# Eleven modulation slots of layer two weighed by GpSimd during the dense mixer

### What is the reference?

```python
def adaln_mods(cvec, w, b):
    m = jax.nn.silu(cvec) @ w + b
    return [t[:, None, :] for t in jnp.split(m, 6, axis=-1)]
...
for l in range(DEPTH):
    sh1, sc1, g1, sh2, sc2, g2 = adaln_mods(c, w_ada[l], b_ada[l])
    h = rmsnorm(xs, norm1_g[l]) * (1.0 + sc1) + sh1
    ...                                   # projection, mixers A, B and C
    xs = xs + g1 * merge_branches(h, oA, oB, oC, w_gate[l], w_branch[l], w_out[l])
    h2 = rmsnorm(xs, norm2_g[l]) * (1.0 + sc2) + sh2
    xs = xs + g2 * channel_mixer(h2, l, ...)   # layer one: dense SwiGLU, layer two: experts
```

### What was edited?

Eleven slots of layer two's modulation matrix leave TensorE's list: three in each of the last three attentions and two in GAP1. GpSimd loads them (two buffers) and, during the dense mixer, multiplies each of a slot's eight row blocks by the per-partition conditioning value and adds the eight blocks, for two vectors: 24 instructions a slot. TensorE then only sums over the partitions, with a column of ones, two slots at a time: after columns 4, 7 and 9 of the first unit (six slots) and 4, 6 and 8 of the second (five). One `ada_end` is added in the middle of a column of each unit. ScalarE's loop over the two units is unrolled.

```diff
-ADA_SLOTS = (8, 4, 8, 7, 6, 6)
-ADA_FROM = (0, 8, 12, 26, 36, 42, 20, 33)
-GAP1, GAP2 = 6, 7
-GAP_SLOTS = {GAP1: 6, GAP2: 3}
-ADA_ORDER = (1, 2, 3, GAP1, GAP2, 4, 5)
+ADA_SLOTS = (8, 4, 8, 4, 3, 3)
+ADA_FROM = (0, 8, 12, 24, 42, 45, 20, 39, 28, 34)
+GAP1, GAP2, UNIT1, UNIT2 = 6, 7, 8, 9
+GAP_SLOTS = {GAP1: 4, GAP2: 3}
+WEIGHED = {UNIT1: 6, UNIT2: 5}
+WEIGHED_AT = {UNIT1: (4, 7, 9), UNIT2: (4, 6, 8)}
+WEIGH_OPS = 24
+N_WEIGHED, N_PAIRS = sum(WEIGHED.values()), sum(len(x) for x in WEIGHED_AT.values())
+ADA_ORDER = (1, 2, 3, GAP1, UNIT1, UNIT2, GAP2, 4, 5)
 ADA_AT = [sum(ADA_SLOTS[:i]) for i in range(7)]
-assert ADA_AT[-1] + sum(GAP_SLOTS.values()) == DEPTH * N_ADA // 2 and ADA_AT[4] % RING == 0 == sum(ADA_SLOTS[4:]) % RING
+assert ADA_AT[-1] + sum(GAP_SLOTS.values()) + N_WEIGHED == DEPTH * N_ADA // 2 and ADA_AT[4] % RING == 0 == sum(ADA_SLOTS[4:]) % RING
...
-ADA_STEPS = {2: (1, 3, 5, 7, 9, 10), 3: (1, 4, 6, 8, 10), 4: (1, 4, 6, 9), 5: (1, 4, 6, 9)}
+ADA_STEPS = {2: (1, 3, 5, 7, 9, 10), 3: (4, 8), 4: (9,), 5: (6,)}
...
-        gap1 = [at(f"gap1_{j}", SLOT, shared + 4 * SLOT * j)[:, :] for j in range(5)] + [at("gap1_5", SLOT, oraw_at)[:, :]]
+        gap1 = [at(f"gap1_{j}", SLOT, shared + 4 * SLOT * j)[:, :] for j in range(GAP_SLOTS[GAP1])]
+        weigh = [at(f"weigh{j}", SLOT, gbuf_at + 4 * SLOT * j, shape=[KD, 256]) for j in range(2)]
+        wpart = at("wpart", 4 * 256, gbuf_at + 8 * SLOT, shape=[4, 256])
+        onecol = at("onecol", 64, gbuf_at + 8 * SLOT + 4096)
+        wsum = at("wsum", 8 * 256, shared + 2 * KF * T * 4 + 6144, shape=[2, 2, 2, 256])
...
-                    if l == 0 and j:
+                    if l == 0 and 0 < j < 3:
                         if j == 1:
                             sp.wait_ge(pv_done, 24)
-                        if j == 3:
-                            sp.wait_ge(mm_done, branch_slot(0, 2, 1) + 1)
                         for i in (2 * j - 2, 2 * j - 1):
-                            if i >= EARLY:
-                                sp.wait_ge(side_in[i % EARLY], gap_wait(GAP1, i % EARLY))
                             gap_slot(GAP1, i)
...
+                if l:
+                    pool.wait_ge(weigh_step, 3 + WEIGH_OPS * N_WEIGHED)
...
+            def weigh_load(n):
+
+                l, c = divmod(ADA_FROM[UNIT1] + n, N_ADA // 2)
+                s = a["w_ada"][l].rearrange("(k p) c -> p k c", p=P)[:, :, 256 * c:256 * c + 256]
+                pool.dma_start(weigh[n % 2][:, :, :], s).then_inc(layer_in[n % 2], 16)
+
+            def weigh_slot(n):
+
+                q = n // 2
+                pool.wait_ge(layer_in[n % 2], 16 * (9 * (n % 2 == 0) + n // 2 + 1))
+                if n % 2 == 0 and q >= 2:
+                    pool.wait_ge(gap_done, GAP_SLOTS[GAP1] + q - 1)
+                x, first = weigh[n % 2], 3 + WEIGH_OPS * n
+                sums = [wsum[:, q % 2, n % 2, v, :] for v in range(2)]
+
+                def add(done, dst, u, v):
+                    pool.wait_ge(weigh_step, first + done)
+                    pool.tensor_tensor(dst, u, v, ALU.add).then_inc(weigh_step, 1)
+
+                for h in range(2):
+                    pool.wait_ge(weigh_step, first + 6 * h)
+                    for k in range(4):
+                        pool.tensor_scalar(wpart[:, k, :], x[:, 4 * h + k, :], sil32[:, 4 * h + k, 30:31], None, ALU.mult
+                                           ).then_inc(weigh_step, 1)
+                    add(6 * h + 4, wpart[:, 0:2, :], wpart[:, 0:2, :], wpart[:, 2:4, :])
+                    add(6 * h + 5, wpart[:, 0, :] if h else sums[0], wpart[:, 0, :], wpart[:, 1, :])
+                add(12, sums[0], sums[0], wpart[:, 0, :])
+                for k in range(KD):
+                    pool.tensor_scalar(x[:, k, :], x[:, k, :], sil32[:, k, 31:32], None, ALU.mult).then_inc(weigh_step, 1)
+                add(21, x[:, 0:4, :], x[:, 0:4, :], x[:, 4:8, :])
+                add(22, x[:, 0:2, :], x[:, 0:2, :], x[:, 2:4, :])
+                add(23, sums[1], x[:, 0, :], x[:, 1, :])
+                if n + 2 < N_WEIGHED:
+                    pool.wait_ge(weigh_step, 3 + WEIGH_OPS * (n + 1))
+                    weigh_load(n + 2)
...
             pool.wait_ge(res_done, 8)
+            pool.wait_ge(weigh_step, 3)
+            pool.wait_ge(layer_in[0], 16 * 9)
+            for n in range(2):
+                weigh_load(n)
+            pool.memset(onecol[:, 0:31], 0.0)
+            pool.memset(onecol[:, 31:32], 1.0)
+            pool.memset(onecol[:, 32:64], 0.0).then_inc(ones_set, 1)
+            pool.wait_ge(gap_done, GAP_SLOTS[GAP1])
+            for n in range(N_WEIGHED):
+                weigh_slot(n)
...
+            def weighed_sums(phase, i):
+
+                pair = i + (len(WEIGHED_AT[UNIT1]) if phase == UNIT2 else 0)
+                slots = range(2 * i, min(2 * i + 2, WEIGHED[phase]))
+                pe.wait_ge(weigh_step, 3 + WEIGH_OPS * (2 * pair + len(slots)))
+                for n in slots:
+                    for v in range(2):
+                        j, r = 2 * (n % 2) + v, 2 * n + v
+                        mm = pe.matmul(ps[32 * j:32 * j + 32, 7, 0:256], onecol[:, 31 - r:63 - r], wsum[:, pair % 2, n % 2, v, :],
+                                       start=(i == 0), stop=(n + 2 >= WEIGHED[phase]), tile_position=(0, 32 * j))
+                mm.then_inc(gap_done, 1)
...
-                        column(s, range(KD))
+                        phase = (UNIT1, UNIT2)[u]
+                        turn_at = WEIGHED_AT[phase][-1] + 1
+                        column(s, range(KD), ada_turner(phase) if s == turn_at else None)
+                        if s in WEIGHED_AT[phase]:
+                            if u and s == WEIGHED_AT[phase][0]:
+                                pe.wait_ge(unit_done, 8 * (u + 1))
+                            if u == 0 and s == WEIGHED_AT[phase][0]:
+                                pe.wait_ge(ones_set, 2)
+                                pe.wait_ge(ada_read, ada_turn(GAP1))
+                            weighed_sums(phase, WEIGHED_AT[phase].index(s))
...
-                            pe.wait_ge(ada_read, ada_turn(GAP1))
+                            pe.wait_ge(ada_read, ada_turn((UNIT1, UNIT2)[u]))
...
+                        if s == WEIGHED_AT[phase][-1] + 1:
+                            ada_rows(phase)
                         unit_hi(s + 2)
+                        if s == WEIGHED_AT[phase][-1] + 1:
+                            ada_end(phase)
```

More of the change, by code:

```diff
@@ L337, in prefix_step_kernel @@
         layer_in = [sem(f"layer_in{l}") for l in range(DEPTH)]
-        pads_set, kv_out = sem("pads_set"), sem("kv_out")
+        pads_set = weigh_step = sem("pads_set_then_weigh_step")
+        kv_out = sem("kv_out")
         pooled_ready, pooly_mm = sem("pooled_ready"), sem("pooly_mm")
@@ L445, in gap_count, with pairs_summed, ada_count, layer_loaded @@
         def gap_count(phase, i):
-            return i + 1 + (GAP_SLOTS[GAP1] if phase == GAP2 else 0)
+            return i + 1 + (GAP_SLOTS[GAP1] + N_PAIRS if phase == GAP2 else 0)
+        def pairs_summed(phase):
+            return GAP_SLOTS[GAP1] + len(WEIGHED_AT[UNIT1]) + (len(WEIGHED_AT[UNIT2]) if phase == UNIT2 else 0)
+        def ada_count(phase):
+            return GAP_SLOTS[phase] if phase in GAP_SLOTS else WEIGHED[phase] if phase in WEIGHED else ADA_SLOTS[phase]
+        def layer_loaded(l):
+            return 16 * (9 + l * (N_WEIGHED // 2))
         def split_count(n):
@@ L618, in _ @@
                             unit_slot(w, s)
-                    sp.wait_ge(gap_done, GAP_SLOTS[GAP1])
+                    sp.wait_ge(gap_done, pairs_summed(UNIT2))
                     for i in range(GAP_SLOTS[GAP2]):
@@ L714, in _ @@
             pool.wait_ge(unit_done, 8 + 8 * N_HALF)
-            pool.wait_ge(gap_done, sum(GAP_SLOTS.values()))
+            pool.wait_ge(gap_done, sum(GAP_SLOTS.values()) + N_PAIRS)
             layer_loads(1)
@@ L817, in ada_end @@
             def ada_end(phase, g=0):
-                n = 2 * (GAP_SLOTS[phase] if phase in GAP_SLOTS else ADA_SLOTS[phase]) if phase else 4
+                n = 2 * ada_count(phase) if phase else 4
                 pe.wait_ge(ada_row, ada_turn(phase) if phase else g + 1)
@@ L1002, in context_transposes @@
             def context_transposes(l):
-                pe.wait_ge(layer_in[l], 16 * 9)
+                pe.wait_ge(layer_in[l], layer_loaded(l))
                 pe.wait_ge(tr_evac, N_TR * l + 6)
@@ L1467, in units, with ada_turner, column @@
                 for u in range(N_HALF):
-                    def column(s, ks):
+                    def ada_turner(phase):
+                        return lambda: ada_end(phase)
+                    def column(s, ks, between=None):
                         w = [x[:, s % RING, :].rearrange("p (w k c) -> p w k c", w=2, k=KD) for x in (whi, wlo)]
                         for j in range(2):
+                            if j and between:
+                                between()
```

(13 more changed lines are left out.)

### Where does the old version spend its time?

The page is one execution under the profiler, slowest core; times in us unless marked ns, Lnnn a source line. Parts: engine busy times, 40 slices in busy tenths (PEclk is TensorE's granted clock), DMA queues, the critical chain, the costliest instruction groups (busy, mean ns, idle before and its releaser), DMA issues.

```text
span 1460.6 us, 22238 instructions
## 1 busy us (share of the span) xinstructions
PE 1432.6 (98%) x8885; PEld 1271.9 (87%) x8885; DVE 924.8 (63%) x1144; ACT 727.0 (50%) x873; POOL 50.6 (3%) x61
## 2 busy tenths in 40 slices
PE   7999999999999999999999999999999999999997
PEld 5789969789999999998899879699888888888884
DVE  5545265555654345436545373747899899989888
ACT  4434254453433233225434272724577777787754
POOL 0100000000000000001000000000000000000020
PEclk9999999999999999999999999999999999999999
DMA  9844365468763354363433372655799999999892
GB/s 326 261 169 154 120 215 183 128 203 274 230 205 120 115 143 128 105 215 116 152 127 116 99 235 71 203 173 152 259 379 382 383 390 388 385 384 387 333 346 86
DMA packets 228634, 322.86 MB, mean 221 GB/s; under 512 B 8453, under 2 KB 154790, under 8 KB 228542
## 3 DMA queue, kind: packets, MB, share of 16 engines
q1 hardware_dynamic: 220160, 296.02, 59.1%
q0 software_dynamic: 6320, 22.27, 4.5%
q10 hardware_dynamic: 2062, 3.24, 0.6%
HBM read 306.54 MB, written 14.96 MB: 220 GB/s over the span
## 4 chain that ended last, share of the span: by engine, by line
PE 92%; DVE 3%; DMA 2%; ACT 1%; issue 1%; SPq 0%; DVEq 0%; ACTq 0%
PE ps L780 26%; PE ps L782 26%; PE ps L781 26%; PE ps L797 2%; PE ps L1028 2%; PE ps L1062 1%; PE ps L1046 1%; DMA mraw<-in_w_ex_up_dram 1%; DMA early<-in_w_ada_dram 1%; PE ps L879 1%; PE ps L1348 1%; PE ps L845 0%; DMA raw<-in_w_ada_dram 0%; PE ps L807 0%; PE ps L1119 0%
## 5 line engine op out<-in xcount | busy, mean ns | idle before, releaser
L780 PE MATMUL ps<-hhi,whi 128*128 128x384 f32 x888 | 298.0, 336 | 0.3 <-DVE hidlo L2727 0.3
L782 PE MATMUL ps<-hhi,wlo 128*128 128x384 f32 x888 | 296.7, 334 | 0.0
L781 PE MATMUL ps<-hlo,whi 128*128 128x384 f32 x888 | 296.7, 334 | 0.0
L2083 DVE TENSOR_TENSOR wlo<-raw,whi 128x2048 fp32r<-128x2048 f32 x65 | 148.6, 2289 | 142.6 <-ACT whi L1582 130.6
L780 PEld LDWEIGHTS ps<-hhi,whi 128*128 128x128 f32 x888 | 166.7, 188 | 2.7 <-issue 2.0
L781 PEld LDWEIGHTS ps<-hlo,whi 128*128 128x128 f32 x888 | 166.7, 188 | 0.3
L782 PEld LDWEIGHTS ps<-hhi,wlo 128*128 128x128 f32 x888 | 166.7, 188 | 0.0
L2599 DVE TENSOR_TENSOR wlo<-mraw,whi 128x2048 fp32r<-128x2048 f32 (+2 forms) x72 | 143.5, 1993 | 16.8 <-ACT whi L1857 16.2
L1857 ACT ACTIVATE whi<-mraw 128x2048 fp32r<-128x2048 f32 (+2 forms) x72 | 120.9, 1680 | 59.3 <-PE ps L782 50.6
L2599 DVE TENSOR_TENSOR wlo<-raw,whi 128x2048 fp32r<-128x2048 f32 (+2 forms) x72 | 144.2, 2019 | 6.0 <-ACT whi L1857 5.6
L1582 ACT ACTIVATE whi<-raw 128x2048 fp32r<-128x2048 f32 x60 | 114.6, 1914 | 66.2 <-PE ps L782 57.7
(11 more groups left out here) (415 smaller groups left out, 2505.6 us busy)
## 6 DMA issues: line engine op xcount, KB each, us to landing
raw<-in_w_ada_dram SPq DMA_DIRECT2D x62, 512.0 KB, 4.8
raw<-in_w_gate_dram SPq DMA_DIRECT2D x48, 512.0 KB, 4.5
raw<-in_w_ex_up_dram SPq DMA_DIRECT2D x24, 1024.0 KB, 8.0
raw<-in_w_ex_down_dram SPq DMA_DIRECT2D x24, 1024.0 KB, 6.7
raw<-in_w_in_dram SPq DMA_DIRECT2D x43, 512.0 KB, 5.8
raw<-in_w_ex_gate_dram SPq DMA_DIRECT2D x16, 1024.0 KB, 7.4
mraw<-in_w_ex_gate_dram SPq DMA_DIRECT2D x16, 1024.0 KB, 8.2
mraw<-in_w_ex_down_dram SPq DMA_DIRECT2D x16, 1024.0 KB, 8.5
```

The lines of the kernel that those rows point to most:

```text
L780: pe.matmul(out, s[0], m[0], start=first, stop=False, **kw)
L781: pe.matmul(out, s[0], m[1], start=False, stop=False, **kw)
L782: return pe.matmul(out, s[1], m[0], start=False, stop=last, **kw)
L2083: dve.tensor_tensor(wlo[:, n % RING, :], raw[:, n % RING, :], whi[:, n % RING, :].bitcast(F32), ALU.subtract).then_inc(lo_done, 1)
```

### How fast was the old version?

| | before |
|---|---|
| time, median of 3 | 1460.96 us |
| profiled execution's own time | 1462.32 us |
| its span | 1460.6 us |
| TensorE busy | 1432.6 us, 98% |
| VectorE busy | 924.8 us, 63% |
| ScalarE busy | 727.0 us, 50% |
| GpSimd busy | 50.6 us, 3% |
| chain that ended last, TensorE's share | 92% |
| DMA, mean | 221 GB/s |

### What happened to the run time?

New time over old: 1.0825, so slower.

The change makes the kernel slower by 8%: 1582.27 us (median of five runs, 1578.74 to 1583.89) against 1460.96; the ratio is 1.0825, with a 95% interval of 1.0814 to 1.0836. The profiled execution took 1581.83 us and its span is 1580.1 us, 119.5 more than before.

What follows compares the result with a forecast made beforehand. The prediction took TensorE to bound the kernel: 7.5 us gained, less about 3 for sums and about 1 for turns, net 3.5; a stall of about 11 us less that 3.5 gave 1468 us, range 1453 to 1488.

Steps and rivals of the forecast that it cites:

- The sign and the mechanism: Whole kernel: slower, chance 0.51, since TensorE would stall in the dense mixer for GpSimd's slots, about 11 us.
- GpSimd's time for a slot: Dense mixer: 11.3 us a slot at VectorE's rate, floor 8.4 from memsets, against 13.8 that TensorE's order wants.
- The port: Dense mixer: VectorE's two-input work blocks GpSimd's reads about 2.9 us of each column, so 11.3 us a slot becomes 17.
- The second unit: Dense mixer: no wait was forecast here; TensorE stands some 20 us in the first unit, part given back as VectorE idles.
- sums and turns: TensorE's added work: six groups of products, about 3 us, and two extra turns of a row, together about 1 us.
- The gain: Three attentions and the gap: eleven slots off TensorE, 11 us, of which 7.5 gained because waits take the rest.
- the other outcome: Dense mixer: GpSimd keeps under 13.8 us a slot, no wait appears, about 1457 us; chance of faster 0.36.

### Why was the prediction wrong?

It forecast 1468 us, within 1453 to 1488; 1582.27 was measured. The sign and the mechanism were right: TensorE stands in the dense mixer waiting for GpSimd's weighed slots. The sizes were not.

**Main cause.** TensorE waits 105.4 us in the dense mixer for GpSimd, which needs 30.2 us a slot where the order of the work leaves 13.8 (six slots by the end of the first unit's tenth column). With GpSimd weighing two of a slot's eight row blocks and all else as changed, the wait was gone and the kernel took 1467.74 us, 114.5 less.

**The step that failed: GpSimd's time for a slot.** The prediction had no row of GpSimd's arithmetic, and took VectorE's 1.12 ns an element for it (2292 ns for 2048), 11.3 us a slot, with a floor of 8.4 from memsets. Alone, with VectorE idle, a slot takes 25.5 us. Two terms were mis-sized. The additions cost about 2.1 ns an element (2.35 us for 1024, 0.72 for 256), about 9 us a slot. The sixteen multiplications of 256 elements by a per-partition value cost 0.91 us each, 14.5 us a slot; by VectorE's rate one would be 0.40 (0.11 and 256 times 1.12 ns), by the memsets 0.30. Put as three products with a broadcast second input, they took 7.4 us a slot, and the kernel 1523.08 us: more inputs read, half the time.

The Trainium skill, "GPSIMD Engine Reference", section "Elementwise — side-by-side cycle accounting", gives 4497 ns for an addition of 2048 elements, 2.2 ns an element; the 2.35 us for 1024 here, 2.3 ns an element, agree. The Trainium skill, "GPSIMD Engine Reference", section "Engine selection", calls GpSimd's one-input work "roughly line-rate"; the measured 0.91 us for 256 elements is 3.6 ns an element, more than the additions' with their two inputs, so it does not hold for this form at this size, and the measurement decides.

**The port, right in kind.** The prediction let VectorE hold GpSimd off for 2.9 us of each column of 8.3, which made a slot 5.7 us longer; it is 4.7 us longer (30.2 against 25.5). That the two come so near is luck: the assumed slot was less than half as long as the real one, and 4.7 is a mean that takes in the slots during which VectorE stood still. The slot from 598.73 to 634.09 us, with VectorE busy for 19.3 us of it, took 35.4, 9.9 longer. With VectorE's two-input splits of the dense mixer replaced by fills, a multiplication went from 1.1 to 1.2 us back to 0.93, and the kernel took 1537.41 us: of 121 us, 45 go with these instructions, and 76 remain without them. The blocking goes both ways: VectorE's cast of the hidden values takes 0.36 us before and up to 3.2 us beside the broadcast products. That longest cast began at 611.22 us, beside a product that ended at 614.21, and ended 0.2 us after it. The Trainium skill, "SBUF — State Buffer", section "Who interferes with whom", calls the pair of ports that the two engines share an exclusive lock; this cast, which lasted until the product was over, agrees.

**The second unit was not safe.** The forecast had a wait in the first unit alone. At 30.2 us, eleven slots last 332 us, more than the whole dense mixer's 276, so TensorE waits 23 us in the second unit, too (14.65 and 8.40 us).

**The clock.** No term stood for it. In the waits TensorE's granted clock falls to 0.50, 1.2 of 2.4 GHz, and it is still there when work comes back: the sum of two slots over the partitions takes 1.08 us behind a wait, against 0.64 at the one place without. In the dense mixer, from the turn of the gap's row on, 120.7 us were lost (388.28 against 267.54): 105.4 waiting, 5.8 the sums and turns that remain when no wait is left, and 9.5 for the rest. The clock can account for that rest: over the 9.2 to 9.8 us behind the five waits it was 0.81, 0.75, 0.71, 0.84 and 0.83, and the missing shares of these stretches add up to about 10 us, an estimate that takes the work to slow down as the clock does.

**The gain: 7.5 us forecast, under 3 measured.** Eleven slots of 1.0 us left TensorE's list. The last attention of layer one gave back 1.7 us of its three. The gap ahead of the dense mixer started its products earlier, but its closing turn of a row came only 2.1 us sooner than before, so it added 0.4 of its two: TensorE came 3.3 us earlier to the dense mixer's first product, and 1.2 of that went again before the turn. A wait for VectorE's normalised tokens is 0.4 of it; the rest was not followed. The two attentions of layer two gave back 0.4 of six: from the end of the dense mixer to the end of the second of them it was 270.51 us instead of 270.93, mainly since the waits there, nearly all for the softmax, rose from 2.1 to 6.8 us. TensorE's waits in both attentions of layer two, in the kernel before and then in the kernel after:

```profile
PE ps L1046 <- DVE ebuf L2307: 0.8, 2, 0.6
PE ps L1046 <- DVE ebuf L2303: 0.7, 1, 0.7
PE ps L1046 <- ACT ptm L1771: 0.4, 1, 0.4
PE ps L1062 <- ACT oraw L1775: 0.2, 1, 0.2
```

```profile
PE ps L1123 <- DVE ebuf L2405: 2.8, 3, 1.2
PE ps L1123 <- DVE ebuf L2401: 2.3, 4, 0.7
PE ps L1123 <- ACT ptm L1864: 1.1, 2, 0.6
PE ps L1105 <- ACT ebuf L1853: 0.6, 1, 0.6
```

The slots had been filling holes there. With 5.8 us paid for sums and turns (4 forecast), the change loses about 3 us up to there even with GpSimd in time: with two of eight blocks weighed the whole kernel took 1467.74 us against 1461.38 beside it. What lies behind the rest of these 6.4 us stays open; of that kernel's five executions, the two at a granted clock of 0.998 took 1464.87 and 1466.19 us, the three at 0.994 to 0.996 took 1467.74 to 1471.39. So the other outcome that the prediction named, 1457 us with GpSimd in time, was not to be had with these slots and places.

### What carries over to other kernels?

Price work for an engine from a row of that engine and that form of instruction; where there is none, a neighbour's rate or a fill is no bound from above, and one measured instruction settles more than a sum by elements. Before taking filler work off TensorE, ask in each place what ends next if it goes: here the softmax and the normalisation were right behind it, and eleven microseconds of matmuls were worth under three. A wait that is placed in the path of the bounding engine should have room for a helper far slower than a neighbour's rate says: here a slot took 25.5 us alone and 30.2 in place, against 11.3 assumed.

### What was not expected of the hardware?

GpSimd multiplied 256 elements by a per-partition value in 0.91 us, and 1024 elements by a broadcast second input in 1.9 us: four times the elements, with one more input, for twice the time. Whether the short form pays per instruction or per element these runs don't separate, as all of its rows have 256 elements. And a short VectorE cast from SBUF to SBUF, 0.36 us alone, took up to 3.2 us beside GpSimd's 1024- and 2048-element products, and the subtraction behind it 1.48 us on average in place of 0.56; TensorE waited 8.3 us for that subtraction.
